# Ones beside the attention values: three memsets on GpSimd in place of two on VectorE

**Profile.** One profiled execution on the slowest core, in us unless ns is written; L12 is line 12 of the kernel. 1 busy time (PEld: TensorE's weight loads), 2 busy tenths in 40 slices (PEclk: granted clock), 3 DMA queues, 4 the chain that ended last, 5 costly groups with the idle time before them and its releaser, 6 DMA issues.

```text
span 2339.8 us, 31227 instructions; the slowest of 8 cores (2302.2 to 2339.8 us)
## 1 busy us (share of the span) xinstructions
PE 2033.1 (87%) x9077; PEld 887.9 (38%) x9244; DVE 1321.1 (56%) x1883; ACT 1075.8 (46%) x1434; POOL 396.0 (17%) x358
## 2 busy tenths in 40 slices
PE   3787857899999998879999998589999797999998
PEld 1333422333333332334444443244444333444443
DVE  1444355454554653556666668557877756566546
ACT  3244325677777797231111112468878834211110
POOL 1312213341332410350000002201000005000000
PEclk8878677999999999999999999789999968999887
DMA  9531113164545513222332224313213341432412
GB/s 186 105 60 25 26 31 68 41 129 84 97 92 96 117 51 100 36 37 31 49 49 37 37 37 109 82 32 67 60 46 64 54 127 16 62 49 39 70 19 108
DMA packets 108319, 153.57 MB, mean 66 GB/s; under 512 B 14208, under 2 KB 70464, under 8 KB 106624
## 3 DMA queue, kind: packets, MB, share of 16 engines
q0 software_dynamic: 72224, 82.38, 24.5%
q1 hardware_dynamic: 35936, 69.19, 9.5%
HBM read 216.58 MB, written 17.33 MB: 100 GB/s over the span
## 4 chain that ended last, share of the span: by engine, by line
PE 76%; DVE 7%; issue 7%; ACT 6%; DMA 3%; POOL 1%; DVEq 0%; ACTq 0%; another core or an unknown queue 0%; POOLq 0%
PE psum L677 76%; DMA w<-w_ada 2%; DVE tmp_m L1317 1%; ACT E L1777 1%; ACT h_mlp L1778 1%; ACT sstat L1777 1%; DVE rot L1317 1%; DVE KT L1317 1%; DMA w<-w_mlp 1%; DVE KTL L1317 1%; DVE PL L1320 1%; ACT sq_m L1777 1%; DVE w L1531 1%; ACT rden L1777 1%; DMA x_b<-xall 0%
## 5 line engine op out<-in xcount | busy, mean ns | idle before, releaser
L677 PE MATMUL psum<-h_mlp,w 128*128 128x512 bf16 (+1 forms) x2193 | 506.7, 384 | 18.4 <-ACT relu L1777 12.3
L1777 ACT ACTIVATE PT<-psum 128x1024 bf16<-128x1024 f32 (+1 forms) x440 | 423.9, 988 | 137.4 <-PE psum L677 133.8
L677 PE MATMUL psum<-act,w 128*128 128x512 bf16 (+1 forms) x1759 | 402.1, 390 | 15.0 <-DVE xT L1317 12.9
L1777 ACT ACTIVATE relu<-psum 128x512 f32<-128x512 f32 (+1 forms) x224 | 131.7, 589 | 545.5 <-PE psum L677 534.8
L677 PEld LDWEIGHTS psum<-h_mlp,w 128*128 128x128 bf16 x2240 | 221.4, 100 | 278.9 <-issue 61.0
L1320 DVE TENSOR_TENSOR act<-relu 128x512 bf16<-128x512 f32 (+1 forms) x224 | 152.7, 683 | 239.4 <-ACT relu L1777 239.4
L677 PE MATMUL psum<-QT,KT 96*128 96x512 bf16 (+2 forms) x896 | 259.2, 372 | 27.8 <-issue 14.2
L677 PEld LDWEIGHTS psum<-act,w 128*128 128x128 bf16 x1792 | 180.4, 101 | 235.1 <-issue 77.7
L677 PE MATMUL psum<-PT,Vh 128*128 128x512 bf16 (+2 forms) x862 | 250.8, 370 | 2.4 <-ACT PT L1777 0.6
L1317 DVE SCALAR_TENSOR_TENSOR xT<-psum,mods,xT 128x512 f32<-128x512 f32 (+1 forms) x288 | 208.9, 733 | 49.1 <-PE psum L677 26.4
L1317 DVE SCALAR_TENSOR_TENSOR x<-psum,mods,x 128x512 f32<-128x512 f32 x216 | 160.7, 750 | 55.2 <-PE psum L677 45.6
(11 more groups left out here) (187 smaller groups left out, 2227.0 us busy)
## 6 DMA issues: line engine op xcount, KB each, us to landing
w<-w_mlp POOLq DMA_DIRECT2D x32, 1024.0 KB, 14.2
w<-w_ada POOLq DMA_DIRECT2D x24, 1024.0 KB, 12.3
x_b<-xall POOLq DMA_DIRECT2D x9, 1024.0 KB, 16.9
T<-rbt SPq DMA_DIRECT2D x16, 512.0 KB, 3.7
RA<-scr_k SPq DMA_DIRECT2D x40, 192.0 KB, 4.0
xT<-xall SPq DMA_DIRECT2D x3, 2048.0 KB, 18.6
x<-scr_x SPq DMA_DIRECT2D x3, 2048.0 KB, 25.9
RB<-scr_k SPq DMA_DIRECT2D x40, 128.0 KB, 4.1
```

What stands on the lines that cost most here:

```text
L677: return eng.matmul(out, lhsT=lhsT, rhs=rhs, start=start, stop=stop)
L1777: return eng.activation(out=out, in_=in_, func=func, scale=scale)
```

**Old kernel.**

| | before |
|---|---|
| time, median of 3 runs | 2319.14 us (2318.3 to 2406.68) |
| time of the profiled execution | 2341.53 us |
| span in its profile, slowest of 8 cores | 2339.8 us (cores: 2302.2 to 2339.8) |
| TensorE matmul busy | 2033.1 us (87%) |
| VectorE busy | 1321.1 us (56%) |
| ScalarE busy | 1075.8 us (46%) |
| GpSimd busy | 396.0 us (17%) |
| share of TensorE in the chain that ended last | 76% |

**Task.**

```python
def pool_mla_latent(h, ckv_ctx, krope_ctx, w_in, ...):
    a_in, q, ckv, k_rope = mla_split(h, w_in, q_lora_norm, kv_lora_norm, w_q_up, mla_q_norm)
    k_lat, v_lat = mla_keys_values(ckv, k_rope, w_kv_up, mla_k_norm)
    k_ctx, v_ctx = mla_keys_values(ckv_ctx, krope_ctx, w_kv_up, mla_k_norm)
    q = rope_tail(q)
    k = jnp.concatenate([rope_tail(k_lat), k_ctx], axis=1)
    v = jnp.concatenate([v_lat, v_ctx], axis=1)
    attn = blocked_attention(q, k, v, MLA_QK ** -0.5).reshape(B, S, MLA_HEADS * MLA_V)
    return jnp.concatenate([pool_mixer(a_in, w_pool, pool_scale), attn], axis=-1) @ w_out

def blocked_attention(q, k, v, scale):
    ...
        s = jnp.einsum('bqhd,bkhd->bhqk', qblk, k, preferred_element_type=jnp.float32) * scale
        p = jax.nn.softmax(s, axis=-1).astype(v.dtype)
        return jnp.einsum('bhqk,bkhd->bqhd', p, v)
```

**Patch.** The two memsets of ones on VectorE go: the one of tiles 0 to 28 (`V_EARLY` is 29) ahead of the queries, and the one of tiles 29 to 39 behind the prologue. GpSimd writes the same ones in three pieces: tiles 0 to 7 ahead of its own share of the prologue, tiles 8 to 23 behind that, and tiles 24 to 39 ahead of unit 9 of head 0. TensorE waits for a piece before the first matmul that reads it. ScalarE, which waited for the first memset ahead of its first evacuation of values, waits instead for the pooling matmuls, whose data lay in the same memory.

```diff
@@ values(g), TensorE
                     if h and t_ == 0:
                         eng.wait_ge(raw_ev.sem, raw_ev.at(h - 1, b + 1))
+                    if h == 0 and t_ in (0, 8, 24) and b in (0, 2):
+                        eng.wait_ge(a_set.sem, a_set.at(0 if t_ < 8 else 1 if t_ < 24 else 2))
                     if h == 0 and b in (0, 2):
@@ VectorE
-            eng.wait_ge(pd_mm.sem, pd_mm.at(3, 3))
-            eng.memset(Vh[:, 0:V_EARLY, :, 64:128], 1.0).then_inc(a_set.sem, a_set.up(0))
             for task in PRO[:5]:
                 prep(task)
             k_stat(9, 0, 4)
             turn(1)
             for task in PRO[5:]:
                 prep(task)
-            eng.memset(Vh[:, V_EARLY:40, :, 64:128], 1.0).then_inc(a_set.sem, a_set.up(1))
             for g in range(8 * UNITS):
@@ ScalarE
             for task in PRO[:5]:
                 if task[0] == "V":
-                    eng.wait_ge(a_set.sem, a_set.at(0))
+                    eng.wait_ge(pd_mm.sem, pd_mm.at(3, 3))
                     v_evac(task[1])
@@ GpSimd
+            eng.wait_ge(pd_mm.sem, pd_mm.at(3, 3))
+            eng.memset(Vh[:, 0:8, :, 64:128], 1.0).then_inc(a_set.sem, a_set.up(0))
+            eng.wait_ge(a_set.sem, a_set.at(0))
             for task in PRO:
                 prep(task)
             ada_load(4)
+            eng.wait_ge(pk_ro.sem, pk_ro.at(0, 1))
+            eng.memset(Vh[:, 8:24, :, 64:128], 1.0).then_inc(a_set.sem, a_set.up(1))
+            eng.wait_ge(a_set.sem, a_set.at(1))
             for g in range(8 * UNITS):
+                if g == 9:
+                    eng.wait_ge(pv_evd.sem, pv_evd.at(11))
+                    eng.wait_ge(pk_ro.sem, pk_ro.at(0, 3))
+                    eng.memset(Vh[:, 24:40, :, 64:128], 1.0).then_inc(a_set.sem, a_set.up(2))
+                    eng.wait_ge(a_set.sem, a_set.at(2))
                 for task in tasks(g):
                     prep(task)
```

**Forecast.** Just before the attention a chain of small steps, not TensorE, was taken to bound the kernel. 2319.1 minus 6.2 for the first memset gives 2312.9; predicted 2312.5 us, range 2305 to 2318.5.

**After the run.** About level: a run takes 0.41% less time than it did.

| | before | after |
|---|---|---|
| time, median | 2319.23 us (6 runs, 2317.12 to 2558.58) | 2309.68 us (6 runs, 2306.98 to 2310.32) |
| ratio to before | | 0.9959, 95% interval 0.9944 to 0.9974 |
| time of the profiled execution | 2341.53 us | 2310.32 us |
| span in its profile, slowest core | 2339.8 us | 2308.6 us |
| VectorE busy | 1321.1 us | 1312.9 us |

The kernel is faster by 0.4%, 6 to 13 us by the interval. The two profiled executions can't be subtracted from each other: the one before was 22 us above its median, because some cores reached the attention over 20 us later than others and some took 27 us longer behind it.

A forecast was written before the change was run, and what follows sets the result against it.

The forecast's parts named there:

- A gain by one term, the first memset, 2312.5 us: Just before the attention: without VectorE's memset of 29 tiles the whole sequence starts earlier; the only term counted.
- The size of that term, 6.2 us: VectorE's memset of 29 tiles ahead of the first queries holds the chain for 6.25 us, counted as minus 6.2 us.
- The second memset brings nothing: VectorE's memset of 2.40 us at 364.13 is off the path, with 2.47 us idle after it; removal brings nothing.
- GpSimd's three pieces cost nothing: Ones added on GpSimd, 1.81 us for the first piece, 3.6 us each for the other two, counted as nothing.
- The clock, one chance in five of up to 6 us more: If the clock stayed up after TensorE's shorter gap, some thirty matmuls of 0.43 us would be halved.
- The way to the other side: Third memset delays the next keys' rotary part by 3.6 us, low clock costs some 6 us more; ends at 2323 us.

**Why the prediction was right, and which term was off.**

The main cause of the gain is that the first memset, tiles 0 to 28, no longer stands on VectorE ahead of the first queries. From VectorE's last addition of the keys' sums ahead of the queries to the first matmul with values the kernel took 37.3 us before and 29.8 us after, on every core. With this memset put back on VectorE, and the rest in one piece on GpSimd, it took 37.3 us again, and the kernel's fastest run 2316.64 us beside 2316.84 us before; with it issued twice, 45.3 us.

- **A gain by one term, the first memset, 2312.5 us.** The direction and the mechanism held: measured were 2309.68 us, inside the range of 2305 to 2318.5. VectorE took up the queries without any idle time, as the prediction argued from operands that lie ready.
- **The size of that term, 6.2 us, was too small: it measured 7.5 us.** The prediction took the memset's length from its row, 6.25 us, and left out the 1.50 us of idle time ahead of it, which the profile calls "issue", time in which the engine waits for nothing that it shows. That idle time goes with the memset and its size: it was 0.38 us ahead of 2,048 elements, 0.54 ahead of 2,816 and 1.50 ahead of 7,424, so with the row it makes 1.04 to 1.05 ns an element. (Idle time and row are 7.75 us; 0.2 us of it did not count, as the row behind the memset began 0.08 us before its end and was 0.12 us shorter than after the change.) The Trainium skill, "VectorE: DVE Perf Modes", section "Zero memsets can be issued as uint32 (trn2)", says that a memset takes one cycle per element whatever the type; by that page's 0.96 GHz an estimate is 1.04 ns, and these runs agree. The Trainium skill, "PSUM — Partial Sum Buffer", section "Specifications (TRN2)", has 1.04 ns for VectorE's memset of 2-byte elements into PSUM on trn2, timed from the rows around it rather than from its own; here, into SBUF, the row alone gives 0.84 ns for 7,424 elements, and with the idle time ahead of it 1.04.
- **The second memset brings nothing.** In its place this held: with tiles 29 to 39 put back on VectorE it was followed by 2.48 us of waiting for TensorE, and the stretch to the first matmul with values stayed at 29.8 us. A core's mean span was 1.1 us over the change, with a standard error of 0.8 us, and the medians were 3.8 us apart, 2.8 over the executions within 8 us of the fastest, so for the total this is less sure.
- **GpSimd's three pieces cost nothing.** This held, and the estimate was near: 3.51 us measured for 4,096 elements, 3.6 forecast. From the first to the last matmul with values it took 554.1 us before and after. That they are pieces matters: 29 tiles in one piece on GpSimd held back the rotary part of the first queries and gave 2.1 us of the 7.5 back.
- **The clock, one chance in five of up to 6 us more.** In the place that the prediction named it did not happen: the granted clock was 0.50 from 334 to 368 us, as before, although TensorE's gap fell from 12.12 to 3.81 us. Further on the clock did differ, as said below.
- **The way to the other side**, the third piece of ones on GpSimd holding back the rotary part of the next keys, to 2323 us: that rotary part came 0.21 us behind it, yet the matmuls with values took no longer.

That the time came out 3 us under the forecast is more than the term that was too small. The median lies 9.6 us under the kernel before, and 9.1 us when run again; over the executions within 8 us of the fastest it is 9.0 and 8.7 us, and the mean span of a core fell by 9.9 us. Of this 7.5 us are shown. The interval of 6 to 13 us holds 7.5. Some of the other 2 us seems to lie behind the last matmul with values of layer 0: there the median core of the kernel took 1388.5 us before, of which 150 us at a granted clock of 0.50, and with the change 1387.0 and, run again, 1387.7 us, with 142 and 144 us at 0.50. The prediction had nothing for this. In the four kernels where GpSimd wrote tiles 8 to 23, and those from 24 on, in pieces of their own, this stretch took 1387.0 to 1387.8 us, with 142 to 147 us at 0.50; in the four others 1388.5 to 1392.7 us, with 150 to 158 us. Single cores of one kernel differ by more than that (before, 1383.0 to 1391.9 us), but they differ with the time at 0.50 too (127 to 156 us). So the lower clock is likely a part of it, and what makes it last longer stays open.

**What to carry to other kernels.**

A long memset on VectorE holds its queue longer than its row says: add the idle time ahead of it, or time it from the rows around it. Work that waits for nothing and is needed late belongs on an engine that idles at that moment, and in pieces that end before that engine is asked for: here the engine brought 5.4 us and the cut 2.1. Compare such a small change by a short stretch between two fixed events on each core: around the edit that repeated to 0.1 us, where the time of the slowest core moved by several. A mean clock of two digits is too coarse for such a comparison; add up the time at each of its levels.

**What the runs showed of the hardware that was not expected.**

- VectorE's memset row is short by 0.2 ns an element. The missing time stands ahead of it as idle "issue" (1.50 us for 7,424 elements). From 2,048 to 7,424 elements on VectorE the stretch to the first matmul with values grew by 5.6 us, 1.04 ns an element, where the rows grew by 4.48 us.
- GpSimd writes the same strided ones faster than VectorE: 1.81, 3.51 and 6.29 us for 2,048, 4,096 and 7,424 elements, against 7.75 us for 7,424 on VectorE with its idle time. Where GpSimd waited for no other engine it stood idle for at most 0.18 us ahead of them.
- The same program took 363.8 to 366.8 us on different cores for the same neighbourhood attention, in one execution. The cores with 366.8 us had 59.6 us of it at a granted clock of 0.50, the others 53 to 57 us.
